# Transposing 32x32 blocks on VectorE in place of TensorE products in a chunk inverse

### What does this kernel compute?

```python
def chunk_gated_delta(q, k, v, beta, g):
    ...
    m = jnp.where(tril_strict, jnp.einsum('bhncd,bhnsd->bhncs', k_beta, k) * decay, 0.0)
    eye = jnp.eye(C, dtype=q.dtype)
    t_mat = lax.linalg.triangular_solve(eye + m, jnp.broadcast_to(eye, m.shape),
                                        left_side=True, lower=True, unit_diagonal=True)
    u = jnp.einsum('bhncs,bhnsd->bhncd', t_mat, v_beta)
    w = jnp.einsum('bhncs,bhnsd->bhncd', t_mat, k_beta * jnp.exp(g)[..., None])
    ...
```

### What was edited?

While the inverted blocks are no larger than 32x32, Z is zero outside its 32x32 diagonal blocks, so a transpose of each 32x32 block is a transpose of the matrix. The first T comes from such a transpose of Z on VectorE and no longer from a product with the identity on TensorE and a ScalarE copy. In levels 1 to 4 the product for Z and its subtraction are left out; after T is updated, VectorE transposes it into Z. Level 5 is as before.

```diff
+    flat_T = B["T"][:, :, :].rearrange("p c n -> p (c n)")[:, 0:TILES * OWN]
 # TensorE
-                elif kind == "tt":
-                    pe.wait_ge(S("z0"), i + 1)
-                    pe.wait_ge(S("vt"), i + 1)
-                    products(5, Z, over(ii)).then_inc(S("tt"), 1)
                 elif kind == "y":
                     if e == 1:
                         pe.wait_ge(S("t0"), i + 1)
+                        pe.wait_ge(S("vt"), i + 1)
...
                     if e < LEVELS - 1:
                         products(5, Z, Yt).then_inc(S("t"), 1)
-                    products(6, Yt, Z).then_inc(S("x"), 1)
+                    else:
+                        products(6, Yt, Z).then_inc(S("x"), 1)
 # ScalarE
-                elif kind == "tt":
-                    act.wait_ge(S("tt"), i + 1)
-                    act.wait_ge(S("y"), 5 * i)
-                    act.activation(Tm, quad(ps[5]), ACT.Copy).then_inc(S("t0"), 1)
 # VectorE
+                elif kind == "tt":
+                    dve.wait_ge(S("z0"), i + 1)
+                    dve.transpose(flat_T, Z_of(par).rearrange("p c n -> p (c n)")).then_inc(S("t0"), 1)
...
                     if e < LEVELS - 1:
                         dve.wait_ge(S("t"), 4 * i + e)
                         dve.tensor_tensor(Tm, Tm, quad(ps[5]), ALU.subtract).then_inc(S("tev"), 1)
-                    dve.wait_ge(S("x"), 5 * i + e)
-                    dve.tensor_tensor(Z, Z, quad(ps[6]), ALU.subtract).then_inc(S("zev"), 1)
+                        dve.wait_ge(S("tev"), 4 * i + e)
+                        dve.transpose(Z.rearrange("p c n -> p (c n)"), flat_T).then_inc(S("zev"), 1)
+                    else:
+                        dve.wait_ge(S("x"), i + 1)
+                        dve.tensor_tensor(Z, Z, quad(ps[6]), ALU.subtract).then_inc(S("zev"), 1)
```

### What does the profiler show before the change?

The page is one execution under the profiler, slowest core; times in us unless marked ns, Lnnn a source line. Parts: engine busy times, 40 slices in busy tenths (PEclk is TensorE's granted clock), DMA queues, the critical chain, the costliest instruction groups (busy, mean ns, idle before and its releaser), DMA issues.

```text
span 1067.3 us, 15686 instructions; the slowest of 8 cores (1059.3 to 1067.3 us)
## 1 busy us (share of the span) xinstructions
PE 898.3 (84%) x6340; PEld 522.5 (49%) x6340; DVE 372.3 (35%) x772; ACT 268.4 (25%) x510; POOL 123.5 (12%) x225
## 2 busy tenths in 40 slices
PE   3998999999999998979999999876777678677775
PEld 2776778787878773449778433221212122121121
DVE  5965556657465644524565111000000000000001
ACT  5563435253443514322335112000000000000001
POOL 5621011111120211002530000000000000000000
PEclk9999899999999998979999999999999999999999
DMA  8522212121222219792457999999999999999996
GB/s 255 189 89 60 72 49 89 48 88 57 79 60 61 79 58 298 248 333 84 138 198 221 328 342 325 329 341 328 342 325 338 329 329 340 323 342 325 332 337 207
DMA packets 67111, 232.50 MB, mean 218 GB/s; under 512 B 9312, under 2 KB 9568, under 8 KB 66016
## 3 DMA queue, kind: packets, MB, share of 16 engines
q1 hardware_dynamic: 67040, 231.51, 66.5%
HBM read 230.95 MB, written 0.52 MB: 217 GB/s over the span
## 4 chain that ended last, share of the span: by engine, by line
PE 46%; DMA 38%; DVE 8%; ACT 5%; issue 2%; SPq 0%; POOL 0%; ACTq 0%
DMA w_more<-w_down 11%; DMA w_more<-w_up 10%; DMA w_more<-w_g 9%; PE ps L568 9%; PE ps L576 7%; PE ps L638 6%; PE ps L579 5%; PE ps L577 5%; DMA w_raw<-w_up 4%; DMA w_raw<-w_down 2%; PE ps L743 2%; DVE w_lo L550 2%; PE ps L749 2%; ACT w_hi L543 1%; DMA w_raw<-w_z 1%
## 5 line engine op out<-in xcount | busy, mean ns | idle before, releaser
L568 PE MATMUL ps<-w_more,n 128*64 128x512 f32 x592 | 155.7, 620 | 53.3 <-DMA w_more<-w_up 33.9
L576 PE MATMUL ps<-xhl,w_hi 128*128 128x512 f32 x256 | 118.3, 462 | 21.0 <-DVE w_lo L550 20.4
L568 PEld LDWEIGHTS ps<-w_more,n 128*64 128x64 f32 x592 | 32.4, 136 | 167.0 <-DMA w_more<-w_up 79.5
L550 DVE TENSOR_TENSOR w_lo<-w_raw,w_hi 128x768 fp32r<-128x768 f32 (+1 forms) x81 | 88.1, 1088 | 68.4 <-ACT w_hi L543 68.1
L568 PE MATMUL ps<-w_more,hid 128*64 128x512 f32 x304 | 82.9, 627 | 34.0 <-DMA w_more<-w_down 33.7
L577 PE MATMUL ps<-xhl,w_hi 128*128 128x512 f32 x256 | 101.9, 398 | 0.0
L579 PE MATMUL ps<-xhl,w_lo 128*128 128x512 f32 x256 | 101.8, 397 | 0.0
L543 ACT ACTIVATE w_hi<-w_raw 128x768 fp32r<-128x768 f32 (+1 forms) x81 | 71.6, 884 | 81.7 <-PE ps L603 52.2
L1689 DVE TENSOR_SCALAR usb<-ps,st 128x512 f32<-128x512 f32 x11 | 8.3, 751 | 204.6 <-PE ps L568 204.6
L1599 ACT ACTIVATE gT<-ps 128x256 f32<-128x256 f32 x11 | 4.2, 384 | 295.5 <-PE ps L1483 295.5
L576 PEld LDWEIGHTS ps<-xhl,w_hi 128*128 128x128 f32 x256 | 49.0, 192 | 36.8 <-issue 25.1
(11 more groups left out here) (326 smaller groups left out, 1471.2 us busy)
## 6 DMA issues: line engine op xcount, KB each, us to landing
w_more<-w_down SPq DMA_DIRECT2D x76, 512.0 KB, 18.5
w_more<-w_up SPq DMA_DIRECT2D x73, 512.0 KB, 19.0
w_more<-w_g SPq DMA_DIRECT2D x70, 512.0 KB, 19.1
w_raw<-w_dn SPq DMA_DIRECT2D x64, 384.0 KB, 3.3
w_more<-w_out SPq DMA_DIRECT2D x26, 512.0 KB, 11.1
w_raw<-w_g SPq DMA_DIRECT2D x18, 512.0 KB, 18.9
w_raw<-w_z SPq DMA_DIRECT2D x16, 512.0 KB, 7.7
w_raw<-w_q SPq DMA_DIRECT2D x16, 512.0 KB, 5.3
```

What stands on the lines that cost most here:

```text
L550: dve.tensor_tensor(w_lo[:, i % R_W, 0:wide(n)], raw_tile(n), w_hi[:, i % R_W, 0:wide(n)].bitcast(F32), ALU.subtract).then_inc(S("lo_done" ...
L568: ins = pe.matmul(ps[bank][half_rows[half], :], x_half, sides[:, half], start=start, stop=stop)
L576: pe.matmul(o, wh, h_, start=start and clears, stop=False, skip_group_check=skip)
```

### How long did it take before?

| | |
|---|---|
| median of 3 runs | 1075.84 us (1070.84 to 1086.31) |
| span of the profiled execution | 1067.3 us, the slowest of 8 cores (1059.3 to 1067.3) |
| TensorE busy | 898.3 us, 84% |
| TensorE weight load busy | 522.5 us, 49% |
| VectorE busy | 372.3 us, 35% |
| ScalarE busy | 268.4 us, 25% |
| chain that ended last | PE 46%, DMA 38%, DVE 8%, ACT 5% |
| L638 (products of the inverse) ps<-T,A | x720, 31.9 us busy |

### Faster or slower?

The kernel now needs 0.75% less time.

The changed kernel takes 1066.1 us, the median of 20 runs (1058.91 to 1118.24); the kernel before takes 1073.3 us in as many runs (1069.34 to 1112.85). The ratio is 0.9925 with a 95% interval of 0.9904 to 0.9946, which is 8.0 us of 1073.3: a small gain, clear of the noise. It compares the fast executions alone, since in some executions a part of the cores is granted a lower clock and the whole takes longer, and so it is not the quotient of the two medians.

The account below looks back on a forecast made before the run. TensorE was taken as the bound, busy 48.44 of 50 us. Heads 1 to 6 give 5.4 us, head 0 0.6, head 7 1, the own pass 2.5: sum 9.5 us, predicted 1067 us, range 1056 to 1076.

Parts of the forecast that it names:

- Heads 1 to 6: Passes with a scan beside the inverse: about 0.9 us gained in each, together 5.4 us.
- head 7: Long projection products stand between levels: up to 2.5 us counts, part lost to weight transfers, taken as 1 us.
- pass 0: Head 0, with no scan in between: a gain of about 0.6 us.
- The first T's group: Sixteen small matmuls per pass on TensorE, with fills behind them: their 0.5 us counts in full.
- the shadow of the wait for T: Level 1: the Z product only fills TensorE's wait for VectorE's T; removing it gains under 0.1 us.
- Level 2: Second level of the inverse: no gain of its own named within the 0.9 us for a head.
- Level 3's 0.3 us: Level 3: T done at 245.99, next product starts at 246.33, so 0.3 us is to be had.
- The own-chunk pass: Ninth pass, long projection products between levels: nothing waits for T, so 2.5 us is gained.
- VectorE's transpose: Levels 1 to 4: four transposes replace four 0.42 us subtractions at about the same length; VectorE has the room.
- the gain reaches the end: After the inverse: later weight streams are released by this work, so the gain should reach the kernel's end.
- The rival to slower: Transposes of some 1 us delay Y's masking and scan, 13 us in all: about 1084; over 2% slower: 0.04.
- The rival to much faster: In the levels, T's wait hides less than read, towards 1053 us; faster by over 2%: 0.09.

### Why was the prediction right, and where its terms were off?

The prediction was 1067 us, from a sum of 9.5 us off a median of 1075.84; measured were 1066.1 us and a ratio of 0.9925, 8.0 us less than 1073.3. The direction, the range and the mechanism held. The main cause is that five groups of small products per pass left TensorE, the busy engine of the first half, and that most of four of them had only filled the wait for VectorE's update of T, the transpose of the inverse. Taking all five away made a steady head 1.16 us shorter (47.71 to 46.55), not the 2.5 us that they occupy.

That the two numbers lie within 1 us of each other is in part luck. Heads 1 to 6 gave 6.6 us where 5.4 were put, and head 7 gave 2.1 for 1; pass 0 gave nothing for 0.6, and the stages behind the own-chunk pass took 1.1 us more for no change. The misses go both ways, and the stages' 10.5 us were not all seen in the whole.

- The first T's group was to count in full, 0.5 us. With that change alone a head fell from 47.71 to 47.23 us, by 0.48. Right.
- The Z product was said to stand in the shadow of the wait for T. The mechanism is right: with the changes of levels 1 to 4 alone a head lost 0.74 us of the 2.0 us of work, and TensorE's wait for T on core 3 rose from 0.8 to 6.3 us up to 520 us. Where the next level's product read another matrix in place of T and so had nothing to wait for, with the same number of products, a head lost 0.83 us more (45.72 us). And with the unused Z product put back into the changed kernel, a head went back to 47.23 us. In levels 1 and 4 the next product follows the T product by 1.20 to 1.21 us with and without the Z product.
- Level 2 was left out of the sum, as if it gave nothing; it gave 0.4 us. This is the term that was mis-sized: 0.9 us for a head of which 1.16 were measured. T was held up there on VectorE by the weight part and two state updates ahead of it, which hang on ScalarE's scan step and that on a scan product of level 1. That scan product stood behind a Z product and moved up 0.5 us with it gone; T then followed its product by 0.86 us in place of 1.26. The sum had followed T back to the T product alone, not to the steps in front of it on VectorE. With the unused Z products put back the distance was 1.26 us again; which of them matters is read from the timelines, and no run took one away alone. Level 3's 0.3 us was right.
- Pass 7 (head 7, with long projection products between the levels) was put at 1 us and lost 2.1 us (50.46 to 48.31, medians of the cores). The drop comes with the Z products: the three kernels that have them took 50.2 to 50.5 us there, the three without 48.3 to 48.7. The cores differ widely, 48.0 to 52.6 us before and 45.4 to 49.2 after, and so does their granted clock. On the cores at 0.96 or 0.97 the mean fell from 49.5 us (four cores) to 48.5 (five), so how much of the 2.1 us is the clock's is open.
- The own-chunk pass was put at 2.5 us and lost 2.8 (69.01 to 66.20). The size fits, but part of it is the clock's. Six cores of the kernel before and three of the changed one have a granted clock of 0.90 in this stage; those took 69.3 and 68.1 us in the mean, a gain of 1.2. The other five cores of the changed kernel stand at 0.92 to 0.95 and took 64.6 to 66.4 us. Whether the removed work brought them the higher clock was not tried.
- Pass 0 (head 0, with no scan beside it) was put at 0.6 us and shows none: 107.38 and 107.34 us. The cores' times of before lie from 106.8 to 109.7, so the term is too small to be seen.
- VectorE's transpose was estimated at the length of the subtraction, 0.42 us; it takes 0.44 us for the first T and 0.45 for Z, and the engine has the room. The Trainium skill (VectorE: DVE Perf Modes, "The three transpose paths") says that this transpose works on 32x32 blocks only; the kernel needs no more up to level 4, and no run here puts a larger block through it. Its figure there is 311 ns for 128x128 bf16; no run here has that shape.
- That the gain reaches the end held nearly. From the first square of mem on, the kernel took 548.7 us before and 549.8 after; the other four kernels took 547.3 to 550.1 there, so a loss of 1 us is no more than one execution differs from the next. The rest is what single cores lose in the changed kernel's profiled execution: two ran at a granted clock of 0.79 for 100 us, and four of the other six have one head that is 1.6 us longer, at a dip of TensorE's clock. On those six the mean span fell by 9.3 us (1062.8 to 1053.4), and four such heads are 1.1 us in that mean. What brings the dips was not tried.

The rival to slower, a transpose of 1 us that delays the masking of Y, did not happen, since 0.45 us fit into VectorE's idle time. The rival to much faster, that T's wait hides less, came true only in level 2.

### What carries over to other kernels?

Before counting removed work as time, look at what the next step on that engine waits for: work that runs beside a wait is free, and removing it uncovers the wait. Then look one step further, because a step that is moved up can release other engines' queues earlier, and with them the very operation that was waited for. When gains are smaller than the spread of whole runs, a repeated stage that agrees within 0.1 us across cores gives the verdict. Where stages are compared, compare cores with the same granted clock: of 2.8 us in the last pass of the inverse 1.2 were left.

### What did the runs show of the hardware?

A transpose of 32x32 blocks in 128x256 float32, from and to SBUF, costs VectorE 0.445 us, nearly what a subtraction with one operand in PSUM costs (0.42 us). The groups of the tile T on core 3 of the changed kernel (duration ns min/median/max, first and last start):

```profile
L1064 DVE STREAM_TRANSPOSE Z<-T x36: 445/445/446, 92.9 to 498.4; 128x256 f32<-128x256 f32 x36
L1055 DVE STREAM_TRANSPOSE T<-Z x9: 436/438/449, 89.6 to 472.0; 128x256 f32<-128x256 f32 x9
```

Some heads take 48.1 us in place of 46.55 though they do the same work. In passes 2 to 6 no core of the kernel before has such a head in its profile; four cores of the changed kernel have one. Windows of the changed kernel, core 6, at the start of such a head:

```profile
201.00:203.00 2.00, 1.44 (x7) 1.05 (x7) 0.13 (x1) 1.98 (x5) 1.86 (x11) 1.00 0.00 0
203.00:205.00 2.00, 1.63 (x6) 1.36 (x7) 1.93 (x4) 0.23 (x1) 1.09 (x2) 0.70 0.14 27
205.00:207.00 2.00, 2.00 (x9) 1.71 (x8) 0.34 (x2) 0.32 (x1) 0.00 (x0) 0.50 0.52 182
```

and at the same place one head earlier, in the same kernel and on the same core:

```profile
154.40:156.40 2.00, 1.44 (x7) 1.05 (x7) 0.11 (x1) 1.97 (x5) 1.86 (x11) 1.00 0.00 0
156.40:158.40 2.00, 1.61 (x8) 1.43 (x9) 1.93 (x4) 0.24 (x1) 1.11 (x2) 1.00 0.21 25
```

After the scan's waits between two heads, with TensorE busy for 1.44 and 1.63 of 2 us, the granted clock fell in the second of these windows to 0.50, that is 1.2 of 2.4 GHz, for about 3 us, and the head took 48.13 us (1.6 us more). At the same place one head earlier, with 1.44 and 1.61 us, it stayed at 1.00. The other kernels without the first T's products or without the Z products had such heads too: the one with the first T alone on all eight cores, and the one with the level changes alone and the one with the unused Z product put back on seven each. The one without the wait for T had none in its passes 3 to 6. Each is one profiled execution, so what decides between them is open. The Trainium skill (TensorE: Matmul & The Clock Gate, "What's actually happening") describes the clock as gated by how busy the array has been recently; the trace agrees that the fall follows the thinner stretch, and shows that the same stretch does not always bring it.
